# Turning convolution inputs, scan groups and head outputs by VectorE from swapped loads

## The chip, the cores and the metric

The kernel runs on one core of a Trainium2 chip. The metric is the device time of one execution in microseconds (us). Before the change the median of three runs is 2681.97 us (2680.12 to 2685.82).

## The reference

A transformer-like block, then two more layers, on 256 tokens of width 2048 (batch 1, fp32), with a final norm after each half. Cut to what the change touches:

```python
# first block: two attentions (stick-breaking and chunked), gates, FFN, per-layer embedding
merged = sigmoid(gate_sb) * (y_sb @ w_sb_out) + sigmoid(gate_ca) * (y_ca @ w_ca_out)
x = x + merged @ w_mix_out
x = x + (silu(g_ff) * u_ff) @ w_ffn_out
x = x + sigmoid(rmsnorm(x, g_ple) @ w_ple_gate) * (p @ w_ple_in)

# even layer: short convolution, scan (4 groups), memory attention
y_a = sc_b * causal_depthwise_conv(sc_c * sc_v, sc_conv_w) * silu(sc_z)
xbc = silu(causal_depthwise_conv(ssd_xbc, ssd_conv_w) + ssd_conv_b)
y_b = group_norm((ssd_chunked(xs, dt, a, bm, cm) + xs * ssd_d) * silu(ssd_z))
x = x + concat([y_a, y_b, y_m]) @ w_out0

# odd layer: latent attention with 16 heads
y_c = causal_block_attention(q_full, k_full, v) * silu(z_c)
x = x + concat([y_c, y_m]) @ w_out1
```

Each `... @ w` needs its left side turned: features on the partitions, tokens along the row. The depthwise convolutions are computed in the same turned layout.

## The kernel before

All weights form one stream of 919 **units** of 128 x 1024 fp32 (512 KB) in a ring of four. SyncE loads a unit to `raw`; ScalarE rounds it to `w_hi` (L1278); VectorE computes the rest, `w_lo` (L1819); TensorE multiplies it in twelve 128x512 products (`unit`, L785 on: eight with `w_hi` at L795, four with `w_lo` at L801), so that fp32 precision comes from two rounded parts.

The order on each engine is written out by hand, instruction by instruction. The stages follow each other: `mem`, `win` (input projection; its last blocks with the attention beside, in a loop of four), `out`, `mix`, `ffn`, `ffo`, `ple`, `gate`, `ein`, `dt`, `ez`, `sc` (four scan groups beside 16 units each), `eout` (short convolution beside), `olow`, `omem`, `uq`, `ukv`, `zc` (16 latent heads beside), `oout`. Work "beside" a stage hangs on **hooks**: on TensorE, hook p stands before unit p; on ScalarE and VectorE hook p stands before the split of unit p + 3 (`LEAD`):

```python
for k in range(units):
    if hook:
        hook(k)
    split(At(U0[stage] + first + k + LEAD, i, per))
```

So a wait in VectorE's hook p holds back the weights from unit p + 3 on. POOL (GpSimd) issues nearly all other DMAs, in the order of its program; a wait there holds back each later DMA. An activation is turned in one of two ways: by TensorE, as a product with the identity into PSUM, 128x128 at a time; or it is stored in DRAM (`d_h`, `d_x`), loaded back in four **swapped loads** (block b of the columns to partitions 32b to 32b+31), and turned by one VectorE transposition of all 32x32 blocks (`turn_blocks`, L1855). Then ScalarE and VectorE make its two rounded parts (`high_blocks`, `low_blocks`).

Names that the steps use: `turn_group` (L1098) turns the gated scan groups `yb`, `ssd` (L1058) the convolution's inputs `u_in`, `short` (L1123) those of the short convolution `sc_in`, `latent_heads` (L1249) the gated head outputs `ybuf` (group n of four heads at hook `GATED + 8n`, `GATED` = 13). In `latent_heads` head J has its scores at hook 2J+1, its probabilities turned and copied to `lpt` (L2562) at 2J+3, its product with the values (L1236) at 2J+4; every fourth hook `turn_pair` (L2513) turns the queries and keys of the next two heads. POOL's `load_v(J)` (L735) has three buffers and waits for the product of head J-3. In the scan VectorE computes the convolution's taps (L2266, hooks 1 to 3), the silu (L2272, hook 5), `bm_t` and `cbm` (hook 7), `xdt` and `xde` (L2294, hook 8), for which TensorE waits at hook 9 (L1076). In the attention head j starts at `HEAD_AT_UNIT[j]`; heads 0 and 2 need `keep` from ScalarE (L1398 on) and a scan `drop` to `left` on VectorE (L1971 to L1981); the probability's copy is `p_t` (L1993), which TensorE needs at L886.

Of the kernel before, what the change touches and what calls it, by code (L numbers as in the profile page):

```python
# [13 lines left out]
P = 128  # L14
# [48 lines left out]
HEAD_AT_UNIT = (1, 3, 6, 9)  # L63
# [35 lines left out]
def program(nc, io, ctx):  # L99
# [85 lines left out]
    def row_of(at, *items):  # L185
# [21 lines left out]
        ("xs", [P, TH, NBW], F32), ("xdt", [P, TH, NBW], F32), ("xde", [P, NBW], F32), ("st", [P, NBW], F32))  # L207
    th = place("th", [P, 6 * TOK], F32, AT + 8 * K)
# [4 lines left out]
    for n, at in enumerate((AT, WD + 60 * K)):  # L213
# [28 lines left out]
    lat_junk = place("lat_junk", [P, 2560], F32, XT + 3 * K)  # L242
    zgt = place("zgt", [P, TH, NBW], F32, WD + 64 * K)
# [41 lines left out]
    blocks_in = sem("blocks_in")  # L285
# [129 lines left out]
    def _(pool):  # L415
# [220 lines left out]
        def load_u(g):  # L636
            pool.dma_start(u_in[:, :, 0:512], ev_v[:, :, bass.ds(g.times(512, 1024), 512)]).then_inc(s_u, 16)
            for m in range(2):
                pool.dma_start(u_in[:, :, 512 + m * P:640 + m * P],
                               ev_v[:, :, bass.ds(g.times(P, 3072 + 512 * m), P)]).then_inc(s_u, 16)  # L640
# [43 lines left out]
        pool.wait_ge(c_ut, 2)  # L684
        pool.wait_ge(c_wt, 2)
# [98 lines left out]
    def _(pe):  # L784
# [263 lines left out]
        def ssd(p, g):  # L1048

            n = At(g)  # L1050
            if p == 0:
                pe.wait_ge(s_u, n.times(48, 48))
                pe.wait_ge(dt_v, 7)
                pe.wait_ge(s_yb, n.times(1, 1))
                for c in range(6):
                    bank = (turn[0], turn[1], ps_s)[c // 2]
                    for t in range(TH):
                        mm = nc.tensor.transpose(bank[:, (c % 2 * TH + t) * P:(c % 2 * TH + t + 1) * P],  # L1058
                                                 u_in[:, t, c * P:(c + 1) * P], ident[:, :])
                mm.then_inc(s_ut, 1)  # L1060
            if p == 7:
# [40 lines left out]
        def sc_beside(p, g):  # L1102
            ssd(p, g)
            if g:
                turn_group(p, g - 1)

        for g in range(4):
            pair_of("sc", 2 * g, 0, 0, 8, x3_t, 0, lambda p: sc_beside(p, g))

        def short(p, j):  # L1110
            if p == 8 + 7 * j:

                if j:
                    pe.wait_ge(c_y, j)
                else:
                    pe.wait_ge(turn_lo, 2 * TURN["x4"] + 2)
                pe.wait_ge(c_u, j + 1)
                pe.wait_ge(c_w, j + 1)
                for src, banks, s_ in ((sc_in[:, :, 1, :], turn, c_ut), (sc_in[:, :, 0, :], (ps_s, ps_y), c_wt)):
                    for h in range(2):  # L1120
                        for c in range(2):
# [1598 lines left out]
```

## Time and profile before

| | |
|---|---|
| Median of three runs | 2681.97 us |
| Profiled execution | 2681.47 us, its span 2679.9 us |
| TensorE's granted clock, mean | 0.998 of full speed |
| TensorE (PE) | 2651.9 us busy (99%), 12119 instructions |
| VectorE (DVE) | 1552.4 us (58%), 1824 |
| ScalarE (ACT) | 1349.4 us (50%), 1787 |
| POOL | 330.5 us (12%), 507 |
| Moved by DMA | 606.97 MB, mean 226 GB/s |

The page gives shares of the whole span. Which engine is waited for in one stage is read from the waits of TensorE and from the timelines: each row there has its start and length in us, the engine, the line, output and inputs with the shape, and in brackets the idle time before it with what ended it.

### The profile page before, as it was taken

How to read it: one execution, taken by the hardware profiler on the slowest of the kernel's cores; microseconds unless marked ns; L12 is line 12 of the kernel's file. 1: busy time of each engine (PE TensorE's matmuls, PEld its weight loads, DVE VectorE, ACT ScalarE, POOL GpSimd, SP SyncE). 2: the span in 40 equal slices, each digit the busy share in tenths (PEclk: the TensorE clock that was granted, in tenths of full speed). 3: DMA queues.
4: the chain of work that ended last, by engine and by line, in shares of the span. 5: the costliest groups of instructions: out<-in, count | busy, mean ns of one | idle time of the engine just before them, and what ended most of it. 6: DMA issues, size and time to landing. Idle time of an engine off the chain costs nothing.

```text
span 2679.9 us, 35985 instructions
## 1 busy us (share of the span) xinstructions
PE 2651.9 (99%) x12119; PEld 2202.8 (82%) x12119; DVE 1552.4 (58%) x1824; ACT 1349.4 (50%) x1787; POOL 330.5 (12%) x507
## 2 busy tenths in 40 slices
PE   9999999999999999999999999999999999999998
PEld 7888888887888888888888878888888889888887
DVE  6444456656555555555454664446777755457764
ACT  6544455654444444444444554446565445554443
POOL 2100032211100000000000111001110100123300
PEclk9999999999999999999999999999999999999999
DMA  8966676677876767677676876666667776686565
GB/s 304 315 220 218 216 232 222 204 252 231 255 224 212 224 207 219 214 224 225 216 220 212 260 226 225 209 205 238 222 225 227 242 244 216 224 269 209 174 215 163
DMA packets 170482, 606.97 MB, mean 226 GB/s; under 512 B 22688, under 2 KB 22736, under 8 KB 169616
## 3 DMA queue, kind: packets, MB, share of 16 engines
q1 hardware_dynamic: 133632, 485.03, 55.4%
q0 software_dynamic: 36032, 119.50, 14.6%
q8 instruction: 65, 1.06, 0.2%
q10 hardware_dynamic: 720, 1.11, 0.1%
q14 instruction: 33, 0.27, 0.0%
HBM read 556.22 MB, written 50.90 MB: 227 GB/s over the span
## 4 chain that ended last, share of the span: by engine, by line
PE 89%; DMA 3%; DVE 3%; issue 3%; ACT 1%; POOL 1%; POOLq 0%; ACTq 0%; SPq 0%; DVEq 0%
PE acc L795 56%; PE acc L801 28%; DMA r_b<-d_x 1%; DMA d_x<-tile 1%; DMA d_h<-tile 1%; DVE w_lo L1819 1%; PE turn L1084 1%; ACT w_hi L1278 1%; POOL r_b L551 0%; PE ps_s L1221 0%; PE ps_s L1222 0%; DMA h_b<-d_h 0%; PE ps_y L886 0%; PE ps_y L989 0%; PE ps_s L873 0%
## 5 line engine op out<-in xcount | busy, mean ns | idle before, releaser
L1819 DVE TENSOR_TENSOR w_lo<-raw,w_hi 128x1024 fp32r<-128x1024 f32 x919 | 1117.5, 1223 | 880.2 <-ACT w_hi L1278 874.0
L1278 ACT ACTIVATE w_hi<-raw 128x1024 fp32r<-128x1024 f32 x919 | 964.8, 1060 | 894.3 <-PE acc L801 807.4
L795 PE MATMUL acc<-w_hi,x_t_hi 128*128 128x512 f32 (+1 forms) x2400 | 950.3, 396 | 4.6 <-ACT w_hi L1278 4.6
L795 PE MATMUL acc<-w_hi,x_t_lo 128*128 128x512 f32 (+1 forms) x2400 | 933.0, 389 | 0.0
L801 PE MATMUL acc<-w_lo,x_t_hi 128*128 128x512 f32 (+1 forms) x2400 | 640.0, 388 | 0.0
L795 PEld LDWEIGHTS acc<-w_hi,x_t_hi 128*128 128x128 f32 x2400 | 450.9, 188 | 96.9 <-ACT w_hi L1278 6.1
L801 PEld LDWEIGHTS acc<-w_lo,x_t_hi 128*128 128x128 f32 x2400 | 450.4, 188 | 92.5 <-DVE w_lo L1819 0.3
L795 PEld LDWEIGHTS acc<-w_hi,x_t_lo 128*128 128x128 f32 x2400 | 450.9, 188 | 90.5 <-issue 1.9
L795 PE MATMUL acc<-w_hi,ff_t_hi 128*128 128x512 f32 x352 | 136.9, 389 | 0.0
L795 PE MATMUL acc<-w_hi,ff_t_lo 128*128 128x512 f32 x352 | 136.9, 389 | 0.0
L801 PE MATMUL acc<-w_lo,ff_t_hi 128*128 128x512 f32 x352 | 94.1, 389 | 0.0
L795 PE MATMUL acc<-w_hi,z_t_hi 128*128 128x512 f32 x224 | 87.5, 391 | 0.0
L795 PE MATMUL acc<-w_hi,z_t_lo 128*128 128x512 f32 x224 | 87.2, 389 | 0.0
L801 PEld LDWEIGHTS acc<-w_lo,ff_t_hi 128*128 128x128 f32 x352 | 66.1, 188 | 13.8
L795 PEld LDWEIGHTS acc<-w_hi,ff_t_hi 128*128 128x128 f32 x352 | 66.1, 188 | 13.7
L795 PEld LDWEIGHTS acc<-w_hi,ff_t_lo 128*128 128x128 f32 x352 | 66.0, 188 | 13.7
L425 POOL DMA_DIRECT2D d_x<-tile x16 | 11.7, 729 | 443.8 <-DVE tile L2068 273.8
L801 PE MATMUL acc<-w_lo,z_t_hi 128*128 128x512 f32 x224 | 59.9, 389 | 0.0
L795 PE MATMUL acc<-w_hi,o_t_hi 128*128 128x512 f32 x144 | 56.5, 393 | 0.0
L795 PE MATMUL acc<-w_hi,o_t_lo 128*128 128x512 f32 x144 | 56.1, 389 | 0.0
L581 POOL DMA_DIRECT2D d_h<-tile x11 | 8.0, 727 | 381.6 <-DVE tile L2092 381.6
L795 PE MATMUL acc<-w_hi,lat_t_hi 128*128 128x512 f32 x136 | 54.9, 404 | 0.0
(400 smaller groups left out, 2696.1 us busy)
## 6 DMA issues: line engine op xcount, KB each, us to landing
raw<-stream SPq DMA_DIRECT2D x919, 512.0 KB, 4.3
d_in<-tile POOLq DMA_DIRECT2D x20, 512.0 KB, 3.7
d_ev<-tile POOLq DMA_DIRECT2D x20, 512.0 KB, 4.5
d_x<-tile POOLq DMA_DIRECT2D x16, 512.0 KB, 4.7
xin<-d_x POOLq DMA_DIRECT2D x16, 512.0 KB, 7.2
d_h<-tile POOLq DMA_DIRECT2D x14, 512.0 KB, 6.4
h_b<-d_h POOLq DMA_DIRECT2D x56, 128.0 KB, 4.5
r_b<-d_x POOLq DMA_DIRECT2D x52, 128.0 KB, 5.7
```

What stands on the lines that cost most here:

```text
L425: pool.dma_start(dst[:, :, bass.ds(b.times(NBW), NBW)], tile[slot][:, :, :])\
L581: pool.dma_start(halves(d_h), tile[0][:, :, :]).then_inc(cols_in, 16)
L795: nc.tensor.matmul(out, src[x][:, chunk + c, t * P:(t + 1) * P], w_hi[:, s, w], start=first and c == 0 and x == 0, stop=False)
L801: mm = nc.tensor.matmul(acc[2 * bank + t][:, 0:width], src[0][:, chunk + c, t * P:(t + 1) * P], w_lo[:, s, w], start=False, stop=last and ...
L1084: nc.tensor.matmul(turn[t][:, w], dec[:, t, h * P:(h + 1) * P], xdt[:, t, w], start=True, stop=True)
L1278: nc.scalar.activation(w_hi[:, u.slot, :], raw[:, u.slot, :], ACT.Copy).then_inc(hi_ready, 1)
L1819: nc.vector.tensor_tensor(w_lo[:, s, :], raw[:, s, :], w_hi[:, s, :].bitcast(F32), ALU.subtract).then_inc(lo_ready, 1)
```

## The change

128 of TensorE's transposes go: all of `u_in` (12 for each of four groups), of `sc_in` (16 for each half), and of the first three groups of `yb` and of `ybuf` (8 each); the fourth groups stay on TensorE. VectorE turns these operands instead, from swapped loads: `u_in` and `sc_in` directly from `d_ev`, where the weights' columns are permuted on the host so that the loads find them in order; `yb` and `ybuf` after a store to `d_h`, by POOL. Some waits move as well: the attention's head 2 starts at hook 5 and not 6; in `out` the loads of the next gates stand behind the blocks' round trip; in `gate` ScalarE's square of `x_raw` moves from the block's end to hook 1 of the next block; `turn_pair` moves from the start of hook 4j to the end of hook 4j-1.

```diff
-HEAD_AT_UNIT = (1, 3, 6, 9)
+HEAD_AT_UNIT = (1, 3, 5, 9)
...
         for n in range(BY_DVE["out"]):
-            if n < 2:
-                load_gates(n, (n + 2) * NBW, n + 3)
             pool.wait_ge(tile_ready, n + 3)
             pool.dma_start(halves(d_h), tile[0][:, :, :]).then_inc(blocks_in, 16)
             pool.wait_ge(blocks_in, OUT_MOVES * n + 16)
             load_blocks(h_b, d_h, TURN["mix"] + n)
+            if n < 2:
+                load_gates(n, (n + 2) * NBW, n + 3)
...
         def sc_pair(i, last):
             g = At(1 + i)
+            if i:
+                pool.wait_ge(s_tile, i)
+                pool.dma_start(halves(d_h), yb[:, :, :]).then_inc(groups_in, 16)
+                pool.wait_ge(groups_in, OUT_MOVES * (i - 1) + 16)
+                for b in range(P // SQ):
+                    pool.dma_start(yb[b * SQ:(b + 1) * SQ, :, :].rearrange("p t (a n) -> p (t a) n", n=P),
+                                   d_h[:, b * P:(b + 1) * P].rearrange("(a j) n -> j a n", j=SQ)).then_inc(groups_in, 16)
             if not last:
                 pool.wait_ge(s_silu, g.times(1))
                 load_u(g)
...
+        def swap_heads(n):
+            pool.wait_ge(l_tile, n + 1)
+            pool.dma_start(halves(d_h), ybuf[:, :, n * NBW:(n + 1) * NBW]).then_inc(heads_in, 16)
+            pool.wait_ge(heads_in, OUT_MOVES * n + 16)
+            if n:
+                pool.wait_ge(turned, 2 * (TURN["oy"] + n))
+            for b in range(P // SQ):
+                pool.dma_start(o_b[b * SQ:(b + 1) * SQ, :, :],
+                               d_h[:, b * P:(b + 1) * P].rearrange("(a j) n -> j a n", j=SQ)).then_inc(heads_in, 16)
...
             for J in (2 * j, 2 * j + 1):
                 load_v(J)
+            if j in (4, 6):
+                swap_heads(j // 2 - 2)
+        swap_heads(2)
...
                 def beside(k):
+                    if b and k == 1:
+                        raw_out(b - 1)
                     if b and k == TURN_AT:
                         tile_out(b - 1)
...
+        def turn_u(g):
+
+            dve.wait_ge(s_u, 64 * (g + 1))
+            dve.wait_ge(s_conv, 3 * g)
+            nc.vector.transpose(u_t[:, :, :].rearrange("p c (a i) -> p c a i", i=SQ),
+                                u_b[:, :, :].rearrange("p a (c i) -> p c a i", i=SQ)).then_inc(s_ut, 1)
...
-            if g:
-                low_group(p, g - 1)
+            if g and p == 5:
+                n = TURN["sy"] + g - 1
+                dve.wait_ge(groups_in, OUT_MOVES * g)
+                dve.wait_ge(turn_lo, 2 * n + 2)
+                nc.vector.transpose(xdt[:, :, :].rearrange("p t (c a i) -> p (t c) a i", c=2, i=SQ),
+                                    yb[:, :, :].rearrange("p t (a c i) -> p c (t a) i", a=4, i=SQ)).then_inc(turned, 2)
+            if g and p == 7:
+                low_blocks(TURN["sy"] + g - 1, xdt[:, :, :].rearrange("p t n -> p (t n)"), z_t, g - 1, 96)
+            if p == 15 and g < 3:
+                turn_u(g + 1)
...
+                for src, dst, ready, done in ((1, sc_u, c_u, c_ut), (0, sc_w, c_w, c_wt)):
+                    dve.wait_ge(ready, j + 1)
+                    dve.wait_ge(c_y, j)
+                    nc.vector.transpose(dst[:, :, :].rearrange("p c (a i) -> p c a i", i=SQ),
+                                        sc_in[:, :, src, :].rearrange("p a (c i) -> p c a i", i=SQ)).then_inc(done, 1)
...
-            if p % 4 == 0 and 0 < p < 32:
-                turn_pair(p // 4)
...
             if p % 4 == 3 and (p + 1) // 4 < 8:
                 rotate((p + 1) // 4)
+                turn_pair((p + 1) // 4)
...
+                if n < 3 and p == GATED + 8 * n + 2:
+                    turn_blocks(TURN["oy"] + n, OUT_MOVES * (n + 1), o_b, o_r, heads_in)
+                if n < 3 and p == GATED + 8 * n + 4:
+                    low_blocks(TURN["oy"] + n, o_r, o_t, n)
```

ScalarE's rounded part of the turned blocks (`high_blocks`) comes at hook 6 of a scan group and at `GATED + 8n + 3` of the heads.

**POOL, latent heads, pass j = 4.** Here `lv` are the value buffers and `q_b`, `k_b` the queries' and keys' swapped loads. Before:

```order
L726 DMA lrope_200<-d_q 128x2x128 [waits l_qr_ps,at_loaded3,l_qk]
L712 DMA q_b<-d_q 32x8x64 x4
L712 DMA k_b<-d_kv 32x8x64 x4
L735 DMA lv_199<-d_kv 128x2x128 [waits l_y_ps,at_loaded1]
L735 DMA lv_197<-d_kv 128x2x128 [waits l_y_ps,at_loaded2]
L726 DMA lrope_195<-d_q 128x2x128 [waits l_qr_ps,at_loaded3,l_qk]
```

And with the change:

```order
L739 DMA lrope_204<-d_q 128x2x128 [waits l_qr_ps,at_loaded3,l_qk]
L725 DMA q_b<-d_q 32x8x64 x4
L725 DMA k_b<-d_kv 32x8x64 x4
L748 DMA lv_203<-d_kv 128x2x128 [waits l_y_ps,at_loaded1]
L748 DMA lv_201<-d_kv 128x2x128 [waits l_y_ps,at_loaded2]
L777 DMA d_h<-ybuf 128x2x512 [waits l_tile]
L782 DMA o_b<-d_h 32x8x128 [waits heads_in]
L782 DMA o_b<-d_h 32x8x128 x3
L739 DMA lrope_199<-d_q 128x2x128 [waits l_qr_ps,at_loaded3,l_qk]
```

The store of the first gated group and its four swapped loads now stand between the value load of head 9 and the next pass's rope load.

**VectorE, latent heads, end of hook 15 and hook 16, with the change.** `lrope` is the rotation of the next pair, `lqk` its transposed queries and keys, `o_b` the swapped blocks of the gated group, `o_r` their turn; the first `w_lo` is unit 18's.

```order
L2555 TENSOR_TENSOR lrope_199<-lrope_199,cosn 128x256 [waits l_rp]
L2557 TENSOR_TENSOR lrope_199<-lrope_199,rswap 128x256 [waits l_rp]
L2540 STREAM_TRANSPOSE lqk<-q_b 128x2x256 [waits at_loaded0]
L2540 STREAM_TRANSPOSE lqk<-k_b 128x2x256
L1856 STREAM_TRANSPOSE o_r<-o_b 128x1024 [waits turn_lo,heads_in]
L1820 TENSOR_TENSOR w_lo<-raw,w_hi 128x1024 [waits hi_ready]
L2625 SCALAR_TENSOR_TENSOR tile_67<-zgt,tile_67 128x1024 [waits sums_out]
L2595 TENSOR_SCALAR ybuf<-ps_y,lsm 128x4x32 [waits l_inv,l_y_ps]
L2595 TENSOR_SCALAR ybuf<-ps_y,lsm 128x4x32
L2584 RECIPROCAL lsm<-lsm 128x2 [waits l_exp]
L1820 TENSOR_TENSOR w_lo<-raw,w_hi 128x1024 [waits hi_ready]
L2587 COPY lpt_194<-turn 128x384 [waits l_pt_ps]
```

The turn of `o_b`, with its wait for the swapped loads, stands ahead of the split of unit 18; before the change there was none, and the pair's transpositions came behind the gated tile (`tile<-zgt`).

**VectorE, a scan group from hook 3's split to hook 8** (`z_t_lo` is the low part of the turned group before, `cv<-th` the silu). Before:

```order
L2343 SCALAR_TENSOR_TENSOR z_t_lo<-ps_y,gain,z_t_hi 128x256 [waits turn_hi]
L2343 SCALAR_TENSOR_TENSOR z_t_lo<-ps_y,gain,z_t_hi 128x256
L1819 TENSOR_TENSOR w_lo<-raw,w_hi 128x1024 [waits hi_ready]
L2272 SCALAR_TENSOR_TENSOR cv<-th,cv 128x1536 [waits s_th]
L1819 TENSOR_TENSOR w_lo<-raw,w_hi 128x1024 [waits hi_ready]
L2276 SCALAR_TENSOR_TENSOR zt<-zth,zt 128x1024 [waits s_zth]
L1819 TENSOR_TENSOR w_lo<-raw,w_hi 128x1024 [waits hi_ready]
L2280 COPY bm_t<-ps_s 128x128 [waits s_cb]
L2282 TENSOR_TENSOR cbm<-ps_s,tri 128x128 x2
L2343 SCALAR_TENSOR_TENSOR z_t_lo<-ps_y,gain,z_t_hi 128x256 [waits turn_hi]
L2343 SCALAR_TENSOR_TENSOR z_t_lo<-ps_y,gain,z_t_hi 128x256
```

And with the change:

```order
L1820 TENSOR_TENSOR w_lo<-raw,w_hi 128x1024 [waits hi_ready] x3
L2284 SCALAR_TENSOR_TENSOR cv<-th,cv 128x1536 [waits s_th]
L2371 STREAM_TRANSPOSE xdt<-yb 128x1024 [waits turn_lo,groups_in]
L1820 TENSOR_TENSOR w_lo<-raw,w_hi 128x1024 [waits hi_ready]
L2288 SCALAR_TENSOR_TENSOR zt<-zth,zt 128x1024 [waits s_zth]
L1820 TENSOR_TENSOR w_lo<-raw,w_hi 128x1024 [waits hi_ready]
L2292 COPY bm_t<-ps_s 128x128 [waits s_cb]
L2294 TENSOR_TENSOR cbm<-ps_s,tri 128x128 x2
L1869 SCALAR_TENSOR_TENSOR z_t_lo<-xdt,gain,z_t_hi 128x256 [waits turn_hi]
L1869 SCALAR_TENSOR_TENSOR z_t_lo<-xdt,gain,z_t_hi 128x256 x3
```

The first pair of `z_t_lo` left its place ahead of the silu; a transposition of `yb` stands behind the silu, and all four `z_t_lo` behind `cbm`.

## Rows read from the trace of the kernel before

**Rows 1.** The page, busy time of each engine (us, share of the span, instructions).
```profile
PE 2651.9 (99%) x12119; PEld 2202.8 (82%) x12119; DVE 1552.4 (58%) x1824; ACT 1349.4 (50%) x1787; POOL 330.5 (12%) x507
```
**Rows 2.** TensorE's waits: in all, times, longest (us).
```profile
PE acc L795 <- ACT w_hi L1278: 5.3, 5, 1.8
PE ps_s L1221 <- DVE lqk L2513: 4.1, 3, 1.4
PE ps_y L886 <- DVE p_t L1993: 3.0, 4, 0.8
PE ps_s L1076 <- DVE xde L2294: 0.5, 3, 0.2
```
**Rows 3.** Timeline (start, us, instructions, [idle before <-releaser]), TensorE, scan group 1.
```profile
1900.20 1.03 PE L1058 MATMUL turn<-ident,u_in 128*128 128x128 f32 x8
1901.07 0.60 PE L1058 MATMUL ps_s<-ident,u_in 128*128 128x128 f32 x4
```
**Rows 4.** Timeline, ScalarE and TensorE, gate's first and third block end.
```profile
1524.85 0.64 ACT L1321 ACTIVATE junk<-x_raw 128x512 f32<-128x512 f32 x1 [3.24 <-DVE x_raw L2134]
...
1527.19 0.50 PE L795 MATMUL acc<-w_hi,x_t_hi 128*128 128x512 f32 x1 [1.02 <-ACT w_hi L1278]
...
1576.42 0.50 PE L795 MATMUL acc<-w_hi,x_t_hi 128*128 128x512 f32 x1 [1.44 <-ACT w_hi L1278]
```
**Rows 5.** Timeline, POOL, VectorE and TensorE, stage out.
```profile
616.05 0.72 POOL L558 DMA_DIRECT2D d_h<-tile  x1
...
627.02 2.34 POOL L551 DMA_DIRECT2D h_b<-d_h  x4 [10.25 <-DMA d_h<-tile]
...
633.75 1.25 DVE L1855 STREAM_TRANSPOSE h_t<-h_b 128x1024 f32<-128x1024 f32 x1 [6.50 <-DMA h_b<-d_h]
...
636.16 1.93 PE L801 MATMUL acc<-w_lo,y_t_hi 128*128 128x512 f32 x4 [2.71 <-DVE w_lo L1819]
...
645.22 0.61 POOL L551 DMA_DIRECT2D h_b<-d_h  x1 [3.05 <-DMA d_h<-tile]
```
**Rows 6.** Stretches: length, busy per engine, clock, DMA share, GB/s; out and gate.
```profile
636.50:640.00 3.50, 3.50 (x10) 2.71 (x10) 3.47 (x5) 3.50 (x4) 0.00 (x0) 0.53 0.49 163
1551.00:1554.50 3.50, 3.50 (x15) 2.89 (x16) 3.47 (x3) 3.50 (x7) 0.80 (x2) 1.00 0.61 215
```
**Rows 7.** Timeline, POOL, VectorE and TensorE, latent heads, hooks 16 to 18.
```profile
2492.29 0.71 POOL L735 DMA_DIRECT2D lv<-d_kv  x1 [7.57 <-PE turn L1211]
...
2493.93 1.23 DVE L2593 SCALAR_TENSOR_TENSOR tile<-zgt,tile 128x1024 f32<-128x1024 f32 x1 [1.09 <-ACT zgt L1789]
...
2497.97 0.56 DVE L2562 COPY lpt<-turn 128x384 f32<-128x384 f32 x1
...
2500.59 0.38 PE L1236 MATMUL ps_y<-lv,lpt 128*128 128x128 f32 x2
```
**Rows 8.** Timeline, POOL and VectorE, a store and its turn in ffn.
```profile
921.77 0.72 POOL L581 DMA_DIRECT2D d_h<-tile  x1 [37.04 <-DVE tile L2092]
...
935.81 1.25 DVE L2107 STREAM_TRANSPOSE h_t<-h_b 128x1024 f32<-128x1024 f32 x1 [0.24 <-DMA h_b<-d_h]
```
**Rows 9.** Timeline, VectorE, scan group 1.
```profile
1924.85 0.87 DVE L2343 SCALAR_TENSOR_TENSOR z_t_lo<-ps_y,gain,z_t_hi 128x256 fp32r<-128x256 f32 x2
...
1928.09 0.69 DVE L2294 TENSOR_TENSOR xde<-xdt,d_end 128x512 f32<-128x512 f32 x1
```
**Rows 10.** Timeline, ScalarE, VectorE and TensorE, attention beside `win`.
```profile
380.86 0.53 ACT L1398 ACTIVATE keep<-z_sb 128x384 f32<-128x384 f32 x1 [1.09 <-DVE z_sb L1960]
...
383.69 1.05 ACT L1278 ACTIVATE w_hi<-raw 128x1024 fp32r<-128x1024 f32 x1
...
386.38 0.55 DVE L1971 SCALAR_TENSOR_TENSOR drop<-z_sb,keep 128x384 f32<-128x384 f32 x1
...
386.52 0.70 PE L886 MATMUL ps_y<-p_t,v_h 128*128 128x256 f32 x2 [0.77 <-DVE p_t L1993]
...
388.00 0.56 DVE L1981 TENSOR_TENSOR left<-z_sb,left 128x384 f32<-128x384 f32 x1
```

More of the change, by code:

```diff
@@ L242, in program @@
     lat_junk = place("lat_junk", [P, 2560], F32, XT + 3 * K)
+    o_b = place("o_b", [P, TOK // SQ, P], F32, END + 8 * K)
+    o_r = place("o_r", [P, 4 * TOK], F32, END + 12 * K)
     zgt = place("zgt", [P, TH, NBW], F32, WD + 64 * K)
@@ L636, in load_u @@
         def load_u(g):
[L637 to L640, printed above, removed]
+            for b in range(P // SQ):
+                w = 1024 + 768 * g.k + 6 * SQ * b
+                pool.dma_start(u_b[b * SQ:(b + 1) * SQ, :, :],
+                               d_ev[:, w:w + 6 * SQ].rearrange("(a j) n -> j a n", j=SQ)).then_inc(s_u, 16)
         def load_ac(g):
@@ L1050, in ssd @@
             n = At(g)
-            if p == 0:
-                pe.wait_ge(s_u, n.times(48, 48))
+            if p == 7:
                 pe.wait_ge(dt_v, 7)
                 pe.wait_ge(s_yb, n.times(1, 1))
[L1055 to L1061, printed above, removed]
                 pe.wait_ge(s_silu, n.times(1, 1))
@@ L1100, in turn_group @@
                     mm.then_inc(turned, 1)
-        def sc_beside(p, g):
-            ssd(p, g)
-            if g:
-                turn_group(p, g - 1)
         for g in range(4):
[L1108 to L1121, printed above, removed]
-                            for t in range(TH):
-                                mm = nc.tensor.transpose(
-                                    banks[h][:, (c * TH + t) * P:(c * TH + t + 1) * P],
-                                    src[:, t, (2 * h + c) * P:(2 * h + c + 1) * P], ident[:, :])
-                        mm.then_inc(s_, 1)
+            pair_of("sc", 2 * g, 0, 0, 8, x3_t, 0, lambda p: ssd(p, g))
         def turn_x4(b):
@@ L1134, in _ @@
             turn_group(q, 3)
-            for j in range(2):
-                short(q, j)
             if q == 6:
@@ L1240, in latent_heads @@
                                      start=False, stop=True).then_inc(l_y_ps, 1)
-            for n in range(4):
+            for n in range(3, 4):
                 for h in range(2):
@@ L1441, in residual, with raw_out @@
         def residual(stage, units, turns, dst, g, col, count, ready, before, gate=None):
+            def raw_out(b):
+                if gate:
+                    act.wait_ge(pl_sum, b + 1)
+                    square(x_raw, 32, At(b), count + 2 * b)
             def tile_out(b):
@@ L1516, in ple_gate @@
             last.then_inc(sums_out, 1)
-            act.wait_ge(pl_sum, b + 1)
-            square(x_raw, 32, At(b), 16 + 2 * b)
         before = residual("gate", 8, TURN["x3"], x3_t, 64, 40, 16, lambda b: (tile_ready, 4 + b + 3),
@@ L1767, in latent_heads @@
                     last.then_inc(l_exp, 1)
-            for n in range(4):
+            for n in range(3):
+                if p == GATED + 8 * n + 3:
+                    high_blocks(TURN["oy"] + n, o_r, o_t, n)
+            for n in range(3, 4):
                 for h in range(2):
@@ L1849, in low, with turn_blocks @@
                 last.then_inc(turn_lo, 1)
-        def turn_blocks(n, count, src, dst):
-            dve.wait_ge(blocks_in, count)
+        def turn_blocks(n, count, src, dst, landed=blocks_in):
+            dve.wait_ge(landed, count)
             dve.wait_ge(turn_lo, 2 * n + 2)
@@ L2261, in ssd @@
                 for c in range(6):
-                    bank = (turn[0], turn[1], ps_s)[c // 2]
-                    u = bank[:, c % 2 * TOK:(c % 2 + 1) * TOK - back]
+                    u = u_t[:, c, 0:TOK - back]
                     ch = At(c + 4 * g) if c < 4 else At(12 + 4 * (c - 3) + g)
@@ L2376, in short @@
                     for c in range(4):
-                        u = turn[c // 2][:, c % 2 * TOK:c % 2 * TOK + TOK - back]
+                        u = sc_u[:, c, 0:TOK - back]
                         w = col2[:, 8 * tap + 4 * j + c:8 * tap + 4 * j + c + 1]
@@ L2669 @@
     w0 = a["w_in0_2"]
[L2670 removed]
+    xbc = np.concatenate([w0[:, 6144:8192].reshape(D, 4, 4, 4, SQ)] + [
+        w0[:, at:at + 512].reshape(D, 4, 1, 4, SQ) for at in (8192, 8704)], axis=2).transpose(0, 1, 3, 2, 4)
+    ein = np.concatenate([w0[:, 9248:EVW], xbc.reshape(D, -1), regroup(w0[:, 4096:5632]),
+                          w0[:, 5632:6144]], axis=1)
     dt = w0[:, 9216:9248].reshape(16, P, 32).transpose(1, 0, 2).reshape(1, P, -1)
[L2672 to L2673 removed]
+    short = w0[:, :4096].reshape(D, 4, 2, 4, 4, SQ).transpose(0, 2, 4, 1, 3, 5).reshape(D, -1)
     out0 = np.concatenate([a["w_out0_2"][1024:], a["w_out0_2"][:1024]])
```

79 lines of the change are left out of this document (44 added, 35 removed).

## Prediction

> **What bounds the kernel now.** I read the page's busy times first: TensorE works 99% of the span [rows 1], so time is lost or won only where TensorE has an instruction more or less, or stands still. The view of TensorE's waits lists where it stands [rows 2]: five waits for the high half of a unit's weights (5.3 us), three for transposed queries and keys in the latent heads (4.1), four for a transposed probability tile in the first attention (3.0), and three of up to 0.2 us for the scan's `xde`. One more, for a low half, is taken from its timeline below. All else must come out of the transposes themselves, or be new waits. VectorE and ScalarE prepare unit p+3 at hook p, in strict order, so a thing put into one hook delays the weights behind it; TensorE feels it when the three units of lead are gone. From the timelines I then took, for each place that the change touches, the work in front of the instruction that TensorE would wait for.
>
> The sum goes against the profiled execution's own 2681.47 us, 0.5 below the median of the three runs (2681.97), which is nothing beside the terms. Under 0.2%, some 5.4 us, a difference cannot be told from none here.
>
> **Transposes taken from TensorE.** Twelve transposes of `u_in` begin at 1900.20; the ninth begins 0.87 us later [rows 3]. So one costs 0.109 us, and 128 of them 13.9 us. The Trainium skill ("VectorE: DVE Perf Modes", section "The three transpose paths") gives a 128x128 transpose on TensorE 390 ns; taken as each one's cost, an estimate by that page saves 49.9 us instead of 13.9 and would make the forecast below 2667.5; the rows show them overlapping, and the sum goes by the rows. Of the 13.9, the 32 of the short convolution are 3.5 and the 24 of the heads 2.6. The 72 in the scan are dealt with below. VectorE takes on two 128x1024 transpositions for each half of the short convolution, 1.25 us each [rows 5], in one hook of a stage where it is not far ahead; I let 0.7 of the 3.5 go and count **-2.8**. For the heads I count **-2.6**.
>
> **The moved waits.** *Gate.* ScalarE stood 3.24 us for `x_raw` before its square, with three splits still to do, and TensorE then stood 1.02 us; the same happens after the two next blocks, the last with 1.44 us [rows 4], the other with the longest such wait, 1.8 [rows 2]. The square now comes behind one more split in the next block: **-4.2**. *Out.* The store of the second block was issued at 616.05, behind two 512 KB gate loads; its blocks' loads went out only at 627.02, VectorE's transposition waited 6.50 us until 633.75, and TensorE stood 2.71 us at 636.16 [rows 5]. The third store, with no gates ahead of it, was through 3.05 us after its issue had ended [rows 5]. With the gates behind the blocks the wait falls below what three units of lead cover. TensorE's granted clock was 0.53 in the 3.5 us behind that stall [rows 6]: 3.5 x 0.47 = 1.6 us more. Together **-4.3**. *Pairs of the heads.* The pair's transposition moves ahead of the gated tile (1.23 us) that made it late [rows 7]; TensorE's wait there was 1.4 us (4.1 in three) [rows 2]. Of three such waits two lie inside the new stalls of the next part, so only one counts: **-1.4**.
>
> **Heads: a round trip that leaves late.** The three gated groups now go to DRAM and come back as blocks. On the POOL queue the store of group 0 stands behind `load_v(9)`, which waits for a product of TensorE's hook 16: it was issued at 2492.29 [rows 7], though the group itself is ready five hooks earlier. VectorE's turn stands in hook 15, ahead of the split of unit 18. So VectorE comes to the turn at about 2491.6, before the store has left. The store goes at 2492.29 + 0.7 = 2493.0. Its way: 0.73 + 3.05 = 3.78 to the loads when little else moves, then 6.73 from the loads' issue to the turn (627.02 to 633.75, while TensorE stood and weights did not move) [rows 5]: D = 10.5. The ffn's same pair, with the weight stream running, took 14.0 (921.77 to 935.81) [rows 8], and the out store behind the gates 17.7 (616.05 to 633.75) [rows 5]; the stream's ring fills soon after VectorE stops, so I take 10.5 and keep 14.0 for the range; nothing shorter than 3.78 + 6.73 is shown. The Trainium skill ("DMA: Bandwidth & Descriptors") gives a DMA about 2 us of fixed cost and some 27 GiB/s to each of 16 engines: an estimate of 3.2 us for each of the two trips, D of 6.4, and by that page 2695.3 for the whole; the rows show 10.5 for the same bytes and decide.
>
> The blocks are there at 2503.5. Behind the turn (1.2 us) come a `w_lo` (1.2), and the work that in the trace lay from the gated tile at 2493.93 to the end of the copy `lpt` at 2498.53, less the two pair transpositions inside it, 3.4 us [rows 7]. That copy is what TensorE's product at hook 18 needs: 2509.2 against 2500.59 before [rows 7], so 8.6 us late, plus 1.6 for the lower clock: 10.2. Group 1 has the same order eight hooks later; group 2 is turned only after the last value load has left early, and costs nothing. Sum **+20.4**; with D = 14.0 it is +27.4.
>
> **Scan groups.** `xde` already decides: TensorE waits up to 0.2 us for it in each of groups 1 to 3 [rows 2], and that is done at 1928.78 [rows 9]. So freeing TensorE earlier gives nothing there. VectorE's work in front of it changes: the two pairs of `z_t_lo` (0.87 each) [rows 9] become four in one place, the first no longer ahead of the silu (-0.8, then +0.9), and a 128x1024 turn comes in (+1.2). That is +1.3 at the least; ScalarE's high half now comes after the turn instead of spread over two hooks, and the blocks land about when VectorE arrives (store behind the tile's store), up to 0.7 more. I take 2.0. TensorE, 2.0 us of transposes lighter but held 0.5 by the silu, arrives 1.5 earlier and stands 2.0 + 1.5 = 3.5 us. The stall of 2.71 was followed by a clock of 0.53, the one of 1.8 in gate by a full one [rows 6]; 3.5 lies beyond the first: +1.6. Three groups: 10.8; group 0 saves 0.6 of its transposes. **+10.2**. Without the lower clock and with 1.3, it is +3.3.
>
> **Attention, head 2 one hook earlier.** Its `keep` chain holds ScalarE from 380.86 to 383.69 [rows 10]. One hook earlier it starts when VectorE's `z` is there, about 378.9, and ends 381.8, but it now stands ahead of the split of unit 9 and not of unit 10: `w_hi` to 382.8, `w_lo` to 384.0, 0.35 for `y_lo`. VectorE's chain from `drop` to `left` (386.38 to 388.56, 2.1 without the pause) [rows 10] came behind the copy `p_t` and now comes ahead of it: 386.4, the next `w_lo` 387.6, the copy 388.15. TensorE wanted it at 386.52 - 0.77 = 385.75 [rows 10]. It stands 2.4 us instead of 0.77, in four iterations: **+6.7**. If the chain hides after all, -3.1; with the lower clock behind each, +13.1.
>
> **Sum.** -2.8 - 2.6 - 4.2 - 4.3 - 1.4 = -15.3; +20.4 + 10.2 + 6.7 = +37.3; net +22.0, so **2703.5 us**.
>
> **Rivals.** *All covered (faster).* The single mechanism is the store of the heads: if the blocks land before VectorE has used up its lead, and likewise in the scan, the change only saves: 2.8 + 2.6 + 4.2 + 4.3 + 4.1, the scan's 7.8 and the attention's 3.1, 28.9 in all: 2652.6. It decides from a store that leaves ten us earlier than `load_v(9)` allows; against it speaks that wait's row. A milder form, the heads' stalls as forecast but scan and attention saving: 2675.7. For it: the scan's lateness is of 2 us, worked out from a chain whose parts may shift. Chances 0.05 and 0.08.
> *Only the heads stall.* Scan and attention come out even: -15.3 + 20.4 = +5.1, 2686.6. For it: `xde` sets the pace before and after, and VectorE might take up its extra work in the weights' lead. Chance 0.20.
> *Longer trips and lower clock.* D = 14.0 as in the ffn, and the attention's stalls followed by the lower clock as well: +7.0 + 6.4, 2716.9. For it: two ffn trips; against: the stream stands still while VectorE waits. Chance 0.16.
> My forecast, with its terms between their bounds (2692 to 2712), has 0.51.
>
> **Numbers.** The range 2680 to 2718 takes in the forecast, the longer trips and nearly all of the case in which only the heads stall, and leaves out both faster forms and the tail of the longest trips. Faster by over 0.2% (below 2676.6): the two faster forms but a little, 0.12. Within: the lower half of the case in which only the heads stall, and that little, 0.12. Slower: the rest, 0.76.
>
> **What would show it.** In the profile after: no `u_in`, `sc_in` or early `ybuf` transposes on TensorE; in its waits, two of about 10 us near hook 18 and 26 of the heads, for `lpt`; three of about 3.5 us for `xde`; four of about 2.4 us for `p_t`; the waits for `w_hi` in gate and for `w_lo` in out gone; VectorE idle some 10 us before each of the first two `o_r` turns, released by the DMA. The forecast is wrong if those turns find their blocks landed, if the scan's groups do not lengthen, or if `p_t` is waited for no longer than now.

## The result, and the profile after

The changed kernel takes 2722.2 us (median of four runs, 2718.99 to 2725.53) against 2681.62 for the kernel before beside it: 1.015 times the time, 95% interval 1.0138 to 1.0162, some 40.6 us more. The profiled execution took 2723.07 us, its span 2721.5, at a mean clock of 0.991 (before 0.998). The forecast of 2703.5 had the sign, but 22 us of these 40; its range ended at 2718.

The page of the changed kernel, span and busy times (us, share, instructions), against [rows 1]:

```profile
span 2721.5 us, 35785 instructions
PE 2657.3 (98%) x11991; PEld 2199.1 (81%) x11991; DVE 1569.7 (58%) x1833; ACT 1347.6 (50%) x1784; POOL 351.0 (13%) x545
```

TensorE has 128 instructions fewer and is busy 5.4 us longer; it stands 36.2 us longer (span less busy: 64.2 against 28.0). So two things happened: it waits, and it works slower. Where it waits stands in the view of its waits (in all, times, longest), against [rows 2]:

```profile
PE ps_y L1229 <- DVE lpt L2587: 15.7, 2, 7.9
PE ps_y L912 <- DVE p_t L1994: 9.5, 4, 2.4
PE ps_s L1094 <- DVE xde L2307: 9.5, 3, 3.2
PE acc L827 <- DVE w_lo L1820: 9.4, 9, 4.5
...
PE turn L858 <- DVE tile L2141: 2.6, 1, 2.6
PE acc L821 <- ACT w_hi L1271: 2.4, 5, 0.7
PE ps_s L1214 <- DVE lqk L2540: 1.9, 1, 1.9
```

The first three are the forecast's three kinds of stall, in its number and nearly in its size (two for `lpt`, four for `p_t`, three for `xde`). The fourth, with one wait of 4.5, is not in the forecast. The row left out (2.9, `ones`) stands at the start, as before. The wait for `lqk` is a new one: those of the three pairs before are gone, and TensorE waits here for heads 2 and 3, whose queries and keys VectorE itself waited 4.76 us for.

How much slower it works: I took the granted clock in stretches of 1 us over the whole span and summed (1 - clock) x TensorE's busy time. That is 1.65 us before, all of it behind the stall in `out` [rows 6], and 18.1 after. In these spells the granted clock is 0.50, the lower of its two levels (1.2 GHz against 2.4); the mean of a stretch that holds more than the spell lies higher. Stretches behind some of the stalls (columns as in [rows 6]): attention's first and second pass, the scan's second and third stall, the short convolution, the first stall of the heads.

```profile
389.00:392.50 3.50, 3.50 (x21) 2.95 (x20) 2.73 (x4) 1.81 (x3) 2.35 (x4) 1.00 0.82 241
442.00:445.50 3.50, 3.50 (x12) 2.72 (x11) 2.61 (x3) 1.33 (x2) 1.41 (x3) 0.53 0.87 256
1998.20:2001.70 3.50, 3.50 (x10) 2.60 (x9) 3.50 (x5) 1.55 (x2) 0.00 (x0) 0.57 0.66 221
2053.30:2060.30 7.00, 6.07 (x13) 4.13 (x14) 6.59 (x8) 1.55 (x2) 0.00 (x0) 0.51 0.52 170
2139.20:2146.20 7.00, 6.97 (x18) 5.48 (x19) 5.74 (x5) 1.99 (x3) 0.00 (x0) 0.55 0.76 257
2534.10:2537.60 3.50, 3.50 (x11) 3.08 (x12) 2.60 (x5) 2.43 (x6) 0.71 (x1) 0.50 0.42 150
```

By place, from the start of a stage's first unit to that of the next stage (the lower clock's part in brackets, summed as above):

| Place (stages) | before | after | measured | forecast |
|---|---|---|---|---|
| Attention (`win`) | 466.93 | 478.00 | +11.1 (5.1) | +6.7 (0) |
| `out` | 92.02 | 87.40 | -4.6 (-1.65) | -4.3 (-1.6) |
| Gate (`gate`, `ein`) | 329.56 | 330.59 | +1.0 (0) | -4.2 (0) |
| Scan (`ez`, `sc`) | 255.74 | 269.35 | +13.6 (6.25) | +10.2 (4.8) |
| Short convolution (`eout`) | 156.85 | 162.27 | +5.4 (3.1) | -2.8 (0) |
| Heads (`zc`) | 133.26 | 147.45 | +14.2 (3.65) | +16.4 (3.2) |
| All others | | | +0.9 (0) | 0 |
| Sum | | | +41.6 (16.5) | +22.0 (6.4) |

These are the two profiled executions, so the sum is 41.6 and not the 40.6 of the medians. Stages that an edit leaves alone differ from profile to profile by up to 4 us: `ein` takes 237.8 to 240.8 in thirteen profiles, `ffn` 479.7 to 483.7, and among the runs below `win` with head 2 at hook 5 takes 478.0 to 481.6 and `eout` with the short convolution as changed 160.5 to 162.3. Of the 19.6 us that are missing, 10.1 are lower clock; the rest is mostly the short convolution and gate.

### The profile page after: what moved, and what is told of

Same layout as the page of the kernel before. It is cut to its first block and busy times, and to the rows that moved or that the text cites. A ratio compares the mean times of both kernels' runs of the same rounds, so it can differ in the third digit from the quotient of the medians.

```text
span 2721.5 us, 35785 instructions
## 1 busy us (share of the span) xinstructions
PE 2657.3 (98%) x11991; PEld 2199.1 (81%) x11991; DVE 1569.7 (58%) x1833; ACT 1347.6 (50%) x1784; POOL 351.0 (13%) x545
## 3 DMA queue, kind: packets, MB, share of 16 engines
q0 software_dynamic: 38688, 125.79, 15.7%
## 5 line engine op out<-in xcount | busy, mean ns | idle before, releaser
L430 POOL DMA_DIRECT2D d_x<-tile x16 | 11.6, 726 | 458.6 <-DVE tile L2069 282.3
```

The costliest lines, as they stand in the source:

```text
L430: pool.dma_start(dst[:, :, bass.ds(b.times(NBW), NBW)], tile[slot][:, :, :])\
```

## The experiments

Each run undoes or mends one place of the changed kernel, and is timed against the kernel before; the theory was that the places add and that each stall is what its place costs. In ratios the changed kernel stands at 1.0150.

**Attention, head 2 back.**

```diff
-HEAD_AT_UNIT = (1, 3, 5, 9)
+HEAD_AT_UNIT = (1, 3, 6, 9)
```

> The changed kernel with one number back: the attention's head 2 starts at hook 6 again. Theory: the changed kernel (2722.2 us) loses 11.4 us in the four attention passes by its unit starts, of which 6.4 are the longer waits for p_t (9.5 us in four against 3.0) and the rest the lower clock behind three of them; undoing the number gives all of it back: 2710.8, and p_t waits of 0.75 us. Rival: only the wait itself counts and the clock would have fallen anyway: 2715.8. Second rival: the lost time reappears in the stage out behind it: above 2718.

Measured 2706.84 us, 1.0085 [1.0068, 1.0102]. `win` takes 466.94, as before (466.93), and the wait has its old size, which is [rows 2] again:

```profile
PE ps_y L912 <- DVE p_t L1994: 3.0, 4, 0.8
```

So the one hook costs 11.1 us in its stage: the waits are 6.5 us shorter and the 5.1 of lower clock are gone, of which the forecast had the first. The rest of the 15.4 between the medians lies in stages that this edit leaves alone.

**The heads' store ahead of the value loads.**

```diff
             load_k(j)
+            if j in (4, 6):
+                swap_heads(j // 2 - 2)
             for J in (2 * j, 2 * j + 1):
                 load_v(J)
-            if j in (4, 6):
-                swap_heads(j // 2 - 2)
```

> The changed kernel with the round trip of the heads' gated groups 0 and 1 issued ahead of the two value loads of its pass instead of behind them. Theory: the store waited only for its place in POOL's queue; it leaves some 8 us earlier, the blocks are there at or just after VectorE's turn, and both waits for lpt (7.9 and 7.7 us) with the clock behind them go: 19 us less, 2703. Rival: the value loads, now 6 us later, or the next pass's queries and keys become what TensorE waits for: less than 8 us gained, above 2714.

Measured 2704.97 us, 1.0085 [1.0063, 1.0107]; `zc` 129.63, 3.6 less than before the change. First the changed kernel's timeline (start, length, idle before it), then this run's:

```profile
2519.35 0.72 POOL L748 DMA_DIRECT2D lv<-d_kv  x1 [7.11 <-PE ps_y L1232]
2520.06 0.71 POOL L777 DMA_DIRECT2D d_h<-ybuf  x1
2523.59 0.60 POOL L782 DMA_DIRECT2D o_b<-d_h  x1 [2.82 <-DMA d_h<-ybuf]
...
2528.35 1.25 DVE L1856 STREAM_TRANSPOSE o_r<-o_b 128x1024 f32<-128x1024 f32 x1 [9.19 <-issue]
2533.47 0.55 DVE L2587 COPY lpt<-turn 128x384 f32<-128x384 f32 x1
2534.08 0.80 PE L1229 MATMUL ps_y<-lv,lpt 128*128 128x128 f32 x2 [7.93 <-DVE lpt L2587]
```

```profile
2508.45 0.72 POOL L777 DMA_DIRECT2D d_h<-ybuf  x1
2514.82 2.33 POOL L782 DMA_DIRECT2D o_b<-d_h  x4 [5.65 <-DMA d_h<-ybuf]
...
2520.30 1.25 DVE L1856 STREAM_TRANSPOSE o_r<-o_b 128x1024 f32<-128x1024 f32 x1 [2.23 <-issue]
...
2526.02 0.49 PE L1229 MATMUL ps_y<-lv,lpt 128*128 128x128 f32 x2 [0.97 <-DVE lpt L2587]
```

And this run's wait, in all, times, longest:

```profile
PE ps_y L1229 <- DVE lpt L2587: 1.8, 2, 1.0
```

The view names no releaser for VectorE's idle time before the turn (`<-issue`); in the changed kernel the last of the four loads lands at 2528.27, just ahead of it. The store goes 11.6 us earlier, and its trip gets longer: 11.9 us from store to turn, 8.3 in the changed kernel, where no weight load was issued between 2514 and 2530. Here the weight stream runs on, and eight loads of queries and keys go out just ahead of the store; which of the two makes the trip longer is not shown. The two waits for `lpt` fall from 15.7 to 1.8 us, so the order of two calls on POOL was nearly the whole stall.

**The scan's turn later in the group.**

```diff
-            if g and p == 5:
+            if g and p == 10:
...
-                nc.vector.transpose(xdt[:, :, :].rearrange("p t (c a i) -> p (t c) a i", c=2, i=SQ),
+                nc.vector.transpose(u_t[:, 0:4, :].rearrange("p c (a i) -> p c a i", i=SQ),
...
-            if g and p == 7:
-                low_blocks(TURN["sy"] + g - 1, xdt[:, :, :].rearrange("p t n -> p (t n)"), z_t, g - 1, 96)
+            if g and p == 13:
+                low_blocks(TURN["sy"] + g - 1, u_t[:, 0:4, :].rearrange("p c t -> p (c t)"), z_t, g - 1, 96)
```

(The high half moves from hook 6 to 12, and the waits that guard the reused buffer go with it.)

> The changed kernel with the scan groups' turn moved behind xde: the transposition at hook 10 into the room of u_t, the high part at hook 12, the low part at hook 13 (before: 5, 6, 7). Theory: the turn and its two parts in front of xde make the three waits of 9.5 us and the lower clock behind them; they go, and the groups get the transposes' saving: 14 less, 2708. Rival: it is the convolution's inputs, turned by VectorE and read from SBUF by ScalarE, that make xde late; then the waits stay above 2 us and the time above 2716.

Measured 2708.78 us, 1.0095 [1.0078, 1.0112]; `sc` 212.02 instead of 224.75 (before 209.91). The changed kernel, then this run:

```profile
1930.10 1.24 DVE L2371 STREAM_TRANSPOSE xdt<-yb 128x1024 f32<-128x1024 f32 x1
1935.80 1.66 DVE L1869 SCALAR_TENSOR_TENSOR z_t_lo<-xdt,gain,z_t_hi 128x256 fp32r<-128x256 f32 x4
1939.84 0.69 DVE L2307 TENSOR_TENSOR xde<-xdt,d_end 128x512 f32<-128x512 f32 x1
1940.59 2.05 PE L1094 MATMUL ps_s<-xde,bm_t 128*128 128x512 f32 x2 [3.17 <-DVE xde L2307]
```

```profile
1936.24 0.69 DVE L2309 TENSOR_TENSOR xde<-xdt,d_end 128x512 f32<-128x512 f32 x1
1936.99 1.12 PE L1094 MATMUL ps_s<-xde,bm_t 128*128 128x512 f32 x2
```

With turn and low halves behind it, `xde` is early enough. What `sc` keeps, 2.1 us above before, lies in the first hooks of the groups: TensorE waits there for `w_lo` (4.3 us in nine) and for the taps' output `cv` (1.6 in four), where before there was none. For each of the three taps VectorE needs 2.45 us, and 1.22 for the split beside it, 3.5 from one to the next against the 2.72 of a unit. Before, it needed as much; that TensorE's own transposes filled the difference then, and that the turn of `u_in` (1.77 us each) in front of the taps adds to it now, is likely but not shown.

**The short convolution in later hooks.**

```diff
-            if k == 7 * j + 8:
+            if k == 9 * j + 8:
```

(and so for every `7 * j +` of the short convolution on ScalarE and VectorE: the second half comes two hooks later.)

> The changed kernel with the second half of the short convolution two hooks later on ScalarE and VectorE (hooks 13, 15, 17, 20 instead of 11, 13, 15, 18). Theory: VectorE was late there because it stood 3.4 us for sc_in, whose load the new transposition releases later; with two hooks more the data is there, and the wait of 4.5 us for w_lo and the lower clock behind it go: 7.7 less, 2714.5. Rival: it is the 2.4 us of transpositions in one hook, wherever it stands: the wait stays at 3 us or more and the time above 2719.

Measured 2728.38 us, 1.0169 [1.0151, 1.0187]: no gain. The wait of 4.5 us for `w_lo` is gone, and a longer one has come:

```profile
PE acc L821 <- DVE z_t_lo L2423: 9.0, 1, 9.0
PE acc L827 <- DVE w_lo L1820: 5.0, 8, 1.9
```

Now the half's own result is late, since TensorE's place for its products was not moved with it, and `eout` takes 165.85. The run doesn't tell what had filled the hook; the rows of the changed kernel do:

```profile
2107.33 2.32 POOL L665 DMA_DIRECT2D sc_in<-d_ev  x4 [21.91 <-DVE sc_w L2399]
2120.10 1.22 DVE L2384 TENSOR_TENSOR sc_in<-sc_in 128x1024 f32<-128x1024 f32 x1 [3.39 <-DMA sc_in<-d_ev]
...
2129.92 1.24 DVE L2399 STREAM_TRANSPOSE sc_u<-sc_in 128x1024 f32<-128x1024 f32 x1
2131.08 1.20 DVE L2399 STREAM_TRANSPOSE sc_w<-sc_in 128x1024 f32<-128x1024 f32 x1
...
2136.81 1.23 DVE L2418 TENSOR_TENSOR sc_y<-sc_w,sc_cv 128x1024 f32<-128x1024 f32 x1
...
2139.23 2.07 PE L827 MATMUL acc<-w_lo,z_t_hi 128*128 128x512 f32 x4 [4.54 <-DVE w_lo L1820]
```

The second half's load waits until VectorE has turned the first half out of the same buffer and leaves at 2107.33. From the start of `eout` that is 25.8 us, and before the change the load left after 25.2; so it leaves hardly later, but its four swapped loads land later, the last 12.8 us after the first has gone out, where the two plain ones took 7.6: VectorE waits 3.39 us, where before it waited for none. Then both turns, the taps and the product stand in one row, 8.1 us (2129.92 to 2138.04) in which no weights are split. The first half has the same row (2104.03 to 2112.16), with its data there, and TensorE waits for no `w_lo` behind it: three units of lead are 3 x 2.72 = 8.2 us. So the full hook alone just fits, and the late load makes it too long.

**One turn per hook in the short convolution.** One of the two turns goes to hook 5 and one to hook 7, the taps stay in hook 8.

```diff
-            if k == 7 * j + 8:
-                for src, dst, ready, done in ((1, sc_u, c_u, c_ut), (0, sc_w, c_w, c_wt)):
+            for at, src, dst, ready, done in ((5, 1, sc_u, c_u, c_ut), (7, 0, sc_w, c_w, c_wt)):
+                if k == 7 * j + at:
...
+            if k == 7 * j + 8:
```

> The changed kernel with the short convolution's two transpositions not in hook 7j+8 with the taps but one in hook 7j+5 and one in hook 7j+7. Theory: sc_in is released a hook earlier, its second load lands in time, and VectorE has 2.4 us less in the hook of the taps: the wait of 4.5 us for w_lo goes, stage eout loses 5 to 7 us against the changed kernel: 2716, eout about 2 us shorter than before the change. Rival: VectorE is late by its whole work in this stage: the wait moves and eout stays within 2 us of 162.

Measured 2715.36 us, 1.0122 [1.0107, 1.0138]; `eout` 156.28, so the stage is back at its old 156.85.

```profile
2116.05 1.23 DVE L2384 TENSOR_TENSOR sc_in<-sc_in 128x1024 f32<-128x1024 f32 x1 [3.52 <-DMA sc_in<-d_ev]
...
2133.80 1.20 PE L827 MATMUL acc<-w_lo,z_t_hi 128*128 128x512 f32 x4 [2.70 <-DVE w_lo L1820]
```

The late load is still there (3.52), TensorE's wait is 2.70 instead of 4.54, and behind it the four products take 1.20 us and not 2.07: no lower clock.

**A second buffer for `sc_in`.**

```diff
+    sc_in = (sc_in, place("sc_in_b", [P, TOK // SQ, 4, P], F32, WD))
...
-        pool.wait_ge(c_ut, 1)
-        pool.wait_ge(c_wt, 1)
```

> The changed kernel with a second sc_in buffer, so that the short convolution's second half is loaded without waiting for the first half's transpositions. Theory: of VectorE's lateness there (4.5 us wait for w_lo) 3.4 us are its wait for that load, which the swapped form lands in up to 11.8 us where the form before took at most 7.4; with the data there the wait falls to about 1 us, the clock stays up, and eout takes 156 to 157 us instead of 160.5 to 162.3: 2717. Rival: VectorE's extra 2.4 us in the taps' hook alone hold TensorE: the wait stays above 3 us.

Measured 2716.78 us, 1.0121 [1.0106, 1.0135]; `eout` 158.76, between 156.85 before and the 160.5 to 162.3 of the changed short convolution.

```profile
2106.28 1.06 ACT L1270 ACTIVATE w_hi<-raw 128x1024 fp32r<-128x1024 f32 x1 [5.22 <-DMA raw<-stream]
...
2117.83 1.20 PE L826 MATMUL acc<-w_lo,z_t_hi 128*128 128x512 f32 x4 [2.52 <-DVE w_lo L1819]
...
2139.52 1.21 PE L826 MATMUL acc<-w_lo,z_t_hi 128*128 128x512 f32 x4 [0.74 <-DVE w_lo L1819]
```

The second half's wait falls to 0.74 us with its hook as full as before, so most of the 4.54 was the late load. A new wait of 2.52 comes in the first half: the second half's loads, now issued at 2091.53, run beside the weight stream, whose loads then land after 11.9 us (median of five between 2091 and 2107; 3.3 in the changed kernel in the same stretch), and ScalarE waits 5.22 us for weights just ahead of the first half's full hook. A late load of either kind ahead of a full hook makes the stall; the spread turns leave some room for it (2.70 above).

**Gate's square back at the block's end.**

```diff
-                raw_out(3)
...
-                    if b and k == 1:
-                        raw_out(b - 1)
...
+            act.wait_ge(pl_sum, b + 1)
+            square(x_raw, 32, At(b), 16 + 2 * b)
```

> The changed kernel with ScalarE's square of x_raw back at the block's end in gate. Theory: in gate the loop from tile over the store, the swapped loads and VectorE's turn to the next tile sets the pace of the blocks (24.9 us in the changed kernel), so moving the square brought nothing: gate and ein together change by less than 1.5 us, and ScalarE's waits of 1 to 1.8 us come back. Rival: the moved square saves its 4.2 us and something else in the changed kernel takes them: gate and ein 4 us longer.

Measured 2720.23 us (two runs), 1.0134 [1.0116, 1.0153]. `gate` and `ein` take 329.80 against 330.59: nothing. In all thirteen profiles they take 329.1 to 331.7, with the square at either place. The waits for `w_hi` are back (5.5 us in six, the longest 1.9; before 5.3 in five, in the changed kernel 2.4 in five). In the changed kernel others stand in their place:

```profile
1549.28 1.25 DVE L1856 STREAM_TRANSPOSE r_t<-r_b 128x1024 f32<-128x1024 f32 x1 [3.63 <-DMA r_b<-d_x]
...
1557.61 0.63 ACT L1314 ACTIVATE junk<-x_raw 128x512 f32<-128x512 f32 x1 [2.29 <-DVE x_raw L2135]
...
1559.20 0.73 POOL L430 DMA_DIRECT2D d_x<-tile  x1 [18.27 <-DVE tile L2141]
1560.10 1.20 PE L827 MATMUL acc<-w_lo,x_t_hi 128*128 128x512 f32 x4 [1.91 <-DVE w_lo L1820]
```

ScalarE still waits 2.29 us for `x_raw`, one hook later; VectorE waits for the blocks of the round trip; TensorE waits for `w_lo` (1.91) and `tile` (2.6). The stores of consecutive blocks come 24.9 us apart, against 23.8 before. The loop from the tile by store, swapped loads, turn and `x_raw` to the next tile sets the pace; who of those beside it waits is no matter.

**Four places mended together** (attention, heads, scan, one turn per hook).

> All four mendings together in the changed kernel: head 2 at hook 6, the heads' stores ahead of the value loads, the scan groups' turn behind xde, the short convolution's transpositions spread. Theory: the stalls are separate, so the gains add: 15 + 17 + 13 + 6 from 2722.2 is 2671, 11 us faster than before the change. Rival: they share a cause (VectorE's total work, DMA load) and the sum falls short: 2680 or more.

Measured 2678.17 us, 0.9973 [0.9964, 0.9983], clock 0.998. From the changed kernel's stages `win` gave 11.1, `sc` 12.5, `zc` 17.2 and `eout` 4.1, in all 44.9, and the span 44.0. Singly the same stages had given 11.1, 12.7, 17.8 and 6.0, in all 47.6: by stage the places nearly add. The result is 7 us above what was expected, where the single medians had been added with what their other stages happened to gain. With the second buffer as well:

> The four mendings and the second sc_in buffer together. Theory: eout gains another 3 to 5 us (158.2 to about 154, under the 156.9 of the kernel before, since the 32 transposes are gone from TensorE): 2674, as fast as the three moved waits alone (2676.8). Rival: eout stays at 158 and the time at 2678.

Measured 2676.3 us, 0.9976 [0.9966, 0.9985]; `eout` falls from 158.18 to 155.05, the total not measurably.

**The moved waits without VectorE's turns.** The kernel before with three edits alone: `out`'s gate loads behind the blocks, gate's square, the pairs of the heads.

> The kernel before with three of the moved waits alone: the gates' loads behind the blocks in out, the square of x_raw in the next block in gate, the pairs' transposition of the heads a hook earlier; no transposes moved to VectorE, head 2 at hook 6. Theory: out gives 4.6, the pairs 2.5 to 4.8, gate nothing: 2673.5 to 2675.5. Rival: gate gives its 4.2 as well: below 2671.

Measured 2676.83 us, 0.9966 [0.9952, 0.9979]. `out` gives 4.6 us and `zc` 4.5. And the same without gate's:

```diff
-            if n < 2:
-                load_gates(n, (n + 2) * NBW, n + 3)
...
+            if n < 2:
+                load_gates(n, (n + 2) * NBW, n + 3)
...
-            if p % 4 == 0 and 0 < p < 32:
-                turn_pair(p // 4)
...
+                turn_pair((p + 1) // 4)
```

> The kernel before with two of the moved waits alone, out's gates and the heads' pairs; the gate's square where it was. Theory: moving the square is worth nothing, since the loop from tile to tile sets gate's pace: 2676 to 2678, as with all three (2676.8). Rival: it was worth its 4 us: 2681.

Measured 2671.88 us, 0.9956 [0.9944, 0.9968], the lowest median of all and below both values expected; its interval overlaps that of the version with gate's move, which has not been told apart from it. The two profiles differ by 5.1 us, and in `mix` and `ffn`, which neither edit touches, by 5.7. Its page and waits:

```profile
span 2670.3 us, 35985 instructions
PE acc L795 <- ACT w_hi L1278: 5.8, 5, 2.4
PE ps_y L886 <- DVE p_t L1993: 3.0, 4, 0.8
```

The waits for `lqk` are gone, as is the one in `out`. So a version without any of the new turns gains as much as the one with all of them and four mended places. Against the three moved waits alone, TensorE with the four mended places is busy 6.9 us less (2643.8 against 2650.7) and stands 9.0 us longer (33.7 against 24.7; for `w_lo` 10.5 in thirteen against 4.2 in three): what the transposes give comes back as small waits.

## Why the forecast was wrong

Three steps failed, and they make up 18.5 of the 19.6 us: the short convolution's term (8.2 us off, 3.1 of it lower clock), gate's (5.2), and the lower clock that the attention's term left out (5.1).

**The lower clock (+10.1 of the 19.6).** In the attention a stall of 2.4 us was counted with no lower clock behind it. The prediction gives no reason for putting it at nothing there; the rows that it had were a stall of 2.71 followed by 0.53 and one of 1.8 followed by 1.00, and 2.4 lies between them. The waits were as forecast (2.36 to 2.39), yet three of four were followed by 0.53 and lost 1.7 us each; the first was not. Nor does a length divide the two cases. Behind the stall of 1.9 us in gate the clock falls in six of eleven profiles and stays up in five, as in these two (the run with head 2 back, then the changed kernel, each from the end of a wait of 1.91; columns as in [rows 6]):

```profile
1549.57:1553.07 3.50, 3.50 (x10) 2.83 (x11) 2.77 (x3) 2.92 (x6) 0.10 (x1) 0.65 0.83 252
1560.10:1563.60 3.50, 3.50 (x15) 2.92 (x16) 2.76 (x3) 2.92 (x6) 0.19 (x1) 1.00 0.84 248
```

The rival with the lower clock in the attention had this part right and came nearest (2716.9), but that is in part luck: 7.0 of its 13.4 us were longer trips of 14.0 us in the heads, and the trips took 8.3. The size of a spell was also short: 1.6 behind each long stall came from a single row; behind the last one of the scan and that of the short convolution 2.95 and 3.1 were lost.

**Short convolution, -2.8 forecast, +5.4 measured.** The step costed what VectorE works, four turns against 0.7 us of savings let go, and counted no wait of TensorE beyond that. It left out that the load changed with it: from two plain loads of 1 MB to four swapped ones of 512 KB for each half, which land after 5.3 to 11.8 us (median 8.1; before 5.1 to 7.4), so that VectorE waits 3.39 us for the second half. And it did not hold the row of instructions in one hook, 8.1 us, against the lead of 8.2: with the load late by 3.39 TensorE waits 4.54 us, and 3.1 of lower clock come behind it (1.45 to 2.6 in the four other profiles with this wait).

**Gate, -4.2 forecast, +1.0 measured.** ScalarE's wait was taken for the cause of TensorE's. It had the same cause as they, the loop through DRAM; taken away there, the time came out as other waits. `gate` took 90.4 us in both kernels. Eight units take 8 x 2.72 = 21.8 us and the loop takes 24 to 25, which the trace of before could have told.

**Scan, +10.2 forecast, +13.6 measured.** The stall was right (3.17, 3.15, 3.16 against 3.5). Missing were the longer spell of low clock behind the last one (+1.45) and the waits in the groups' first hooks (2.4 us in six for `w_lo`, 1.6 in four for `cv`).

**Heads, +16.4 forecast, +14.2 measured.** The place, the cause and the number of stalls were right, and the experiment shows the cause. The size was off: the round trip took 8.3 us (2520.06 to 2528.35), not the 10.5 that the two rows of `out` had given, the stalls 7.9 and 7.7 instead of 8.6. The prediction's estimate by the fixed cost and rate of the Trainium skill ("DMA: Bandwidth & Descriptors", section "Anatomy of one DMA — SWDGE (gpsimd) path") was 6.4: the trace, with 8.3, lies between. The transposes' -2.6 did not show: with the store ahead of the value loads `zc` takes 129.63, and with the moved pairs alone, without any turn, 128.78.

**Attention's wait and `out`** came as forecast: 9.5 us in four for `p_t` against 4 x 2.4 (that is 6.5 more than before; the prediction added 6.7), and -4.6 against -4.3. In `out`, after the change, VectorE waits 0.46 us for the second block instead of 6.50 [rows 5]. The transposes too: all 128 are gone; that they gave back nothing in the end is the sum of the waits put in their place. (The 390 ns that the prediction takes from the Trainium skill, "VectorE: DVE Perf Modes", section "The three transpose paths", are stated there for bf16; these operands are fp32, and twelve in a row begin 0.109 us apart [rows 3].)

What stays open: what decides whether the clock falls. In the seven profiles with head 2 at hook 5 it fell behind all 21 waits of the second to fourth pass (2.36 to 2.40 us); behind the first it stayed up in five (2.36 to 2.74), and in two, with waits of 3.03 and 3.13, it fell before the wait had ended. Open is also which of the small waits that are left in the mended kernel takes the last microseconds.

## What to carry to other kernels

Where one engine is busy 99% of the time, a piece of work taken from it gains its row's time at most (here 0.109 us a transpose), while a stall of 2.4 us on it was followed by 1.7 us more lost to the clock; so look first at the longest row of instructions that the helper engine gets in one hook, hold it against the lead (here 8.1 us against 8.2), and ask how late its load may land. A load that moves to another place or form can also make the main stream's loads late. Put a store that starts a round trip through DRAM ahead of everything in its queue that waits for the bottleneck engine. A wait that stands beside others in one loop is no cost of its own: take the loop's length, and only then the waits.

## What the runs showed of the hardware

The clock behind a stall does not follow from the stall's length alone: waits of 1.9 us in gate were followed by the lower clock in six profiles of eleven, waits of 2.36 to 2.39 us in three passes of four, while behind a wait of 2.70 (one turn per hook) it stayed up. The fall can come after the engine has gone on: behind the wait of 2.52 (second buffer) the four products ran in 1.20 us, their length at the full clock, and the 3.5 us from the wait's end still had a mean of 0.69:

```profile
2117.83:2121.33 3.50, 3.50 (x11) 2.81 (x12) 3.50 (x4) 0.86 (x1) 0.00 (x0) 0.69 0.66 212
```

Four swapped loads of the same bytes landed later and more unevenly than plain ones (up to 11.8 us against 7.4). The three 512 KB weight loads issued beside the second half's landed after 9.5 to 10.8 us, beside the plain ones before after 5.7 to 6.0. A store with its reload of 512 KB took 8.3 us while the weights stood still, and 11.9 while their stream ran and eight other loads had just gone out.
